# The last stage of a decoder layer with tokens as the stationary operand: 512 moving columns, seven of ten sums kept in PSUM

## The chip, the core and the metric

One core of one Trainium2 chip runs the whole kernel. The metric is the device time of one execution in microseconds, given as the median of several runs. PE is the matrix engine (PEld its weight loads), DVE the vector engine, ACT the scalar engine, POOL the general engine, which also issues the gathers of single rows, and SP the engine that issues most other transfers.

## The reference

A layer of a decoder for 1024 tokens of width 1024, in fp32: a gated mix of a convolution and stick-breaking attention, then cross-attention into 256 memory tokens, then the sub-layer that this change touches, a retrieval of single-neuron experts, and a final norm:

```python
expert = i1 * PEER_KEYS + i2                     # 16 of 16384 for each of 8 heads and each token
gate = jax.nn.softmax(best_v, axis=-1)
u = u_emb[e_blk]
a = jnp.einsum('bthkd,btd->bthk', u, h_blk)
act = (jax.nn.gelu(a) * g_blk)
out = jnp.einsum('bthk,bthkd->btd', act, v_emb[e_blk])
x = x + out
return rms_norm(x, norm_final_g)
```

## The kernel before

The kernel treats the 1024 tokens in two ways. For 640 tokens (`TD`, five tiles of 128, `ND`) the experts are computed densely: all 128 x 128 experts for all these tokens, with the gate zero where an expert was not picked. For the other 384 tokens (three tiles, `GT`) the picked rows of `u` and `v` are gathered. Both kinds run side by side in the last phase, `spread_value_phase`, and its value stage is what the change rewrites.

In the value stage the 128 keys of the first axis are taken in 32 groups of four (`E`, `NG`). The work for one group is this:

- SP loads, for each of the four keys, a tile of activations (`act`, 320 KB) and of gates (`graw`, 320 KB, in pieces of 512 bytes), and the group's 4 x 128 rows of `v` in four parts (`vraw`, 512 KB each). A buffer is loaded again as soon as the instruction that read it last is done.
- DVE multiplies activations by gates (`weigh`, line 2720). ACT rounds products and values to the PE's fast fp32 format (`weighted_high`, `values`), and DVE computes the rest that the rounding left (`split` and `low`, line 2653). So each operand has a high and a low part.
- PE multiplies in three passes (high by high, low by high, high by low; `three_pass`, lines 163 to 165). A tile of `v` is stationary, 128 keys by 128 channels, and tokens move, 384 or 256 at a time. For each of eight channel tiles and two token halves that is one job of four keys, so sixteen jobs and 192 products in a group.
- A job's sum goes to PSUM. Sums of the even channel tiles stay there through two jobs; the others pass through two banks, and DVE adds eight of the sixteen to `acc` in SBUF in each group (`add`, line 2730). `acc` starts from the residual `x`. PE waits for these adds before it uses the bank again.
- POOL gathers, for the 384 other tokens, twelve times 128 rows of `v` of 4 KB in each group (`fetch`, line 2670; twelve slots, `v_slots`), and DVE adds each, scaled, to `y` (`weigh_pick`, line 2740). A slot is fetched anew once its row was added.

The order on each engine is written out by hand. DVE's is a table of places among the sixteen jobs (`LOWS`, `PICKED`); SP's is a loop over groups in the order in which buffers come free. After the last group the sums are squared on ACT, added over channels by DVE and by a product with ones on PE, and scaled; then `acc` is stored in sixteen pieces and `y` in three.

Of the kernel before, what the change touches and what calls it, by code (L numbers as in the profile page):

```python
# [1783 lines left out]
def select_phase(nc, h_hi, h_lo, front, pairs, tiles, picks, tail_stored, x_out, pairs_in, a_out, x2t, u_stream, u_rows):  # L1784
# [7 lines left out]
    with Phase(nc, "select") as m:  # L1792
# [91 lines left out]
        def _(sync):  # L1884
            sync.dma_start(x_out[:, NC - 1], xT[:, NC - 1]).then_inc(x_stored, 16)
            u = 0
            for n, kind in enumerate(KINDS):
                for c in range(2):
                    x = 2 * n + c
                    if x + 4 < 2 * N:  # L1890
                        pr.load(sync, x + 4)
                    if x == 0:
                        sync.wait_ge(x_copied, GT)
                        sync.dma_start(x2t, picks.x[:]).then_inc(x2t_stored, 16)
                    if n == N - 2 and c == 0:
                        sync.dma_start(tiles.raw[0][:], u_stream[0]).then_inc(ahead_loaded, 16)
                    if kind is None:
                        sync.wait_ge(pr.read, 2 * x + 2)
                        sync.dma_start(a_out[u], pr.dense(c)).then_inc(pr.freed[c] if n < N - 1 else tail_stored, 16)
                        u += 1  # L1900
# [457 lines left out]
class Experts1:  # L2358
# [23 lines left out]
    def store(self, sync, tile0, n, h):  # L2382
        sync.wait_ge(self.gelu, 2 * n + h + 1)
        sync.dma_start(self.a_out[tile0 + n, :, DENSE[h]], self.out[h][n % 5][:]).then_inc(self.stored[h][n % 5], 16)
# [34 lines left out]
def spread_value_phase(nc, h_hi, h_lo, tiles, picks, tail_stored, h_hi_at, front, front_at, u_stream, a_out, g_out, x_in, v_stream, final_gain, out,  # L2419
# [9 lines left out]
    with Phase(nc, "spread") as m:  # L2429
# [28 lines left out]
        QC = NC // NQ  # L2458
        QG = 2 * QC
        SG = NQ * QG  # L2460
        AG = SG // 2
        KB = 1024
        acc = m.at("acc", [P, NC, TD], F32, h_hi_at)
        act = m.at("act", [P, E, TD], F32, front_at)
        vraw = m.at("vraw", [P, NQ, E, QC * P], F32, front_at + 16 * KB)
        vlo = [m.at(f"vlo{q}", [P, E, QC * P], F32R, front_at + (32 + 4 * q) * KB if q < 3 else gate2_at) for q in range(NQ)]
        x_first = m.at("x_first", [P, TD], F32, gate2_at + 4 * KB)
        graw = m.at("graw", [P, E, TD], F32, stage_at)
        vhi = m.at("vhi", [P, NQ, E, QC * P], F32R, stage_at + 16 * KB)
        ahi = [m.at(f"ahi{par}", [P, E, TD], F32R, at) for par, at in enumerate((stage_at + 32 * KB, h_hi_at + 32 * KB))]  # L2470
        alo = [m.at(f"alo{par}", [P, E, TD], F32R, at) for par, at in enumerate((stage_at + 32 * KB + 16 * TD, h_hi_at + 32 * KB + 16 * TD))]
        g_sb = m.at("gain", [P, NC], F32, tiles.at + 34 * 1024 + 256)
        ones = m.at("ones", [P, P], F32, tiles.at + 34 * 1024 + 288)
        VALUE = (384, 256)
        token_half = [slice(0, VALUE[0]), slice(VALUE[0], TD)]

        def product_of(k, h):

            q, turn = k // QC, k % QC
            if turn == 0:  # L2480
                return banks[:, q, 0:VALUE[0]] if h == 0 else banks[:, 4 + q // 2, q % 2 * 256:q % 2 * 256 + VALUE[1]]
            return banks[:, 6 + h, 0:VALUE[h]]

        sums = [banks[:, h, 0:VALUE[h]] for h in range(2)]
        LAST_MADE = (tuple(range(NC)), (0, 2, 1, 4, 3, 6, 5, 7))
        LAST_ADDED = (tuple(range(NC)), (0, 2, 1, 3, 4, 6, 5, 7))
# [9 lines left out]
        c_loaded, ones_made = m.sem("c_loaded"), m.sem("ones_made")  # L2496
        x_loaded = [m.sem(f"x_loaded{q}") for q in range(NQ)]
        a_loaded = [m.sem(f"a_loaded{e}") for e in range(E)]
        g_loaded = [m.sem(f"g_loaded{e}") for e in range(E)]
# [4 lines left out]
        o_done = m.sem("o_done", start=2 * SG)  # L2504
        added = m.sem("added", start=2)
        act_room, gate_room = act[:].rearrange("p e t -> p (e t)"), graw[:].rearrange("p e t -> p (e t)")

        def room(row, h, at, n=1):

            return row[:, TD * at + n * VALUE[0] * h:TD * at + n * VALUE[0] * h + n * VALUE[h]]  # L2510

        norms = [Rsqrt(m, f"norm{h}", VALUE[h], (room(gate_room, h, 0), room(act_room, h, 3), room(gate_room, h, 1))) for h in range(2)]
        square_of = [room(act_room, h, 0, 2).rearrange("p (b t) -> p b t", b=2) for h in range(2)]
        total_of = [room(act_room, h, 2) for h in range(2)]
        x_rest = m.sem("x_rest")
        squared = [m.sem(f"squared{h}") for h in range(2)]
        summed = [m.sem(f"summed{h}") for h in range(2)]
        sum_done = [m.sem(f"sum_done{h}") for h in range(2)]
        sum_read = [m.sem(f"sum_read{h}") for h in range(2)]
        y_made, out_stored = m.sem("y_made"), m.sem("out_stored")  # L2520
# [17 lines left out]
        def groups(eng, body, last, first=True):  # L2538
# [3 lines left out]
            with eng.Fori(0, NG // 2 - 1) as gg:  # L2542
                for par in range(2):
# [9 lines left out]
        y_sq = m.at("y_sq", [P, GT], F32, picks.small_at)  # L2553
# [5 lines left out]
        y_loaded, y_squared, y_read = m.sem("y_loaded"), m.sem("y_squared"), m.sem("y_read")  # L2559
        y_norm = Rsqrt(m, "y_norm", GT, [m.at(f"y_{what}", [P, GT], F32, picks.small_at + 32 * (i + 1))[:]  # L2560
                                         for i, what in enumerate(("mean", "inv", "rstd"))])
# [4 lines left out]
        def _(sync):  # L2566
            def load_tile(e, i, j):
                if j is not None:
                    sync.wait_ge(alo_made, j)
                sync.dma_start(act[:, e], a_out[i].rearrange("a p t -> (a p) t")).then_inc(a_loaded[e], 16)  # L2570

            def load_gates(e, i):
                sync.dma_start(graw[:, e].rearrange("p (n t) -> p n t", t=P),
                               g_out.rearrange("n p a t -> a p n t")[i].rearrange("a p n t -> (a p) n t")).then_inc(g_loaded[e], 16)

            def load_values(q, i, j):
                if j is not None:
                    sync.wait_ge(vlo_made, j)
                sync.dma_start(vraw[:, q], v_stream[i, q].rearrange("a p e n -> (a p) e n")).then_inc(v_loaded[q], 16)

            def beside(half):

                if half == -1:
# [3 lines left out]
                    for h in range(2):  # L2587
                        sync.dma_start(x_first[:, DENSE[h]], x_in[:, 1, H * h:H * h + HALF[h]]).then_inc(x_loaded[0], 16)
                    load_tile(0, ds(0, 1), None)
                    load_values(0, ds(0, 1), None)  # L2590
                if half == 3:
                    load_tile(1, ds(1, 1), None)
                if half == 4:
                    sync.wait_ge(stored, 16 * NS * ND)
                    load_gates(0, ds(0, 1))
                    load_gates(1, ds(1, 1))
                    for e in range(2, E):
                        load_tile(e, ds(e, 1), None)
                        load_gates(e, ds(e, 1))
# [14 lines left out]
            def load_sums(q):  # L2614
                for h in range(2):
                    part = slice(q * QC, q * QC + QC)
                    sync.dma_start(acc[:, part, DENSE[h]], x_in[:, part, H * h:H * h + HALF[h]]).then_inc(x_loaded[q], 16)

            load_sums(1)
            load_tile(0, ds(E, 1), 1)  # L2620
            load_gates(0, ds(E, 1))
            sync.dma_start(y[:], x2t).then_inc(y_loaded, 16)
            for e in range(1, E):
                if e + 1 < NQ:
                    load_sums(e + 1)
                load_tile(e, ds(E + e, 1), e + 1)
                load_gates(e, ds(E + e, 1))
            for q in range(NQ):
                load_values(q, ds(1, 1), q + 1)
            for h in range(2):  # L2630
# [471 lines left out]
```

## Time and profile before

| | |
|---|---|
| median of three runs | 4014.8 us (4000.76 to 4019.63) |
| the profiled execution | 4030.23 us |
| its span, first to last instruction | 4028.1 us |
| PE busy in the span | 3712.1 us, 92% |
| DVE busy | 3050.8 us, 76% |
| POOL busy | 1722.4 us, 43% |
| ACT busy | 1459.1 us, 36% |
| read from HBM | 726.96 MB |

Times in the profile are counted from the first instruction. The value stage fills about the last quarter of the span. A busy time is not a bound by itself: durations of products overlap, so the rate is read from the starts of successive instructions. The figure called DMA share is the mean of packets in flight over the 16 DMA engines and can be a little over 1.

### The profile page before, as it was taken

How to read it: one execution, taken by the hardware profiler on the slowest of the kernel's cores; microseconds unless marked ns; L12 is line 12 of the kernel's file. 1: busy time of each engine (PE TensorE's matmuls, PEld its weight loads, DVE VectorE, ACT ScalarE, POOL GpSimd, SP SyncE). 2: the span in 40 equal slices, each digit the busy share in tenths (PEclk: the TensorE clock that was granted, in tenths of full speed). 3: DMA queues.
4: the chain of work that ended last, by engine and by line, in shares of the span. 5: the costliest groups of instructions: out<-in, count | busy, mean ns of one | idle time of the engine just before them, and what ended most of it. 6: DMA issues, size and time to landing. Idle time of an engine off the chain costs nothing. (4 is left out here: it accounts for less than half of the span.)

```text
span 4028.1 us, 61931 instructions
## 1 busy us (share of the span) xinstructions
PE 3712.1 (92%) x21687; PEld 3283.1 (82%) x21687; DVE 3050.8 (76%) x5230; ACT 1459.1 (36%) x2548; POOL 1722.4 (43%) x1268
## 2 busy tenths in 40 slices
PE   6999999998899999889999999999887999999996
PEld 5766677666577886688888989998886999999996
DVE  5677776777753503379999998788755999999998
ACT  3455555566552423222222222224432222222222
POOL 2433444333222111015566554452214655677682
PEclk9999999998999999899999999999998999999998
DMA  2111111111343312148898887874569999999995
GB/s 88 45 49 52 53 37 53 43 53 53 121 176 132 116 47 80 73 155 304 289 344 322 322 317 281 299 308 167 223 243 350 389 387 391 375 372 356 392 367 202
DMA packets 314926, 848.44 MB, mean 211 GB/s; under 512 B 28624, under 2 KB 122064, under 8 KB 310736
## 3 DMA queue, kind: packets, MB, share of 16 engines
q1 hardware_dynamic: 201232, 400.92, 28.6%
q0 software_dynamic: 110592, 402.70, 26.5%
q10 hardware_dynamic: 2880, 41.94, 2.5%
q8 instruction: 129, 2.11, 0.2%
q14 instruction: 93, 0.76, 0.1%
HBM read 726.96 MB, written 118.49 MB: 210 GB/s over the span
## 5 line engine op out<-in xcount | busy, mean ns | idle before, releaser
L2670 POOL DMA_INDIRECT spread_vrow<-in_v_rows,spread_row_of x384 | 617.1, 1607 | 331.0 <-DVE spread_y L2740 214.0
L1919 POOL DMA_INDIRECT join_urow<-in_u_rows,select_row_now x384 | 513.7, 1338 | 513.6 <-DVE join_rows L2219 226.2
L163 PE MATMUL spread_banks<-spread_ahi,spread_vhi 128*128 128x384 f32 (+1 forms) x2048 | 640.6, 313 | 52.6 <-DVE spread_acc L2730 32.0
L163 PE MATMUL select_products<-h_hi,shared_pair_hi 128*128 128x256 f32 (+2 forms) x1856 | 609.3, 328 | 74.5 <-DVE shared_raw_low L1736 69.7
L164 PE MATMUL spread_banks<-spread_alo,spread_vhi 128*128 128x384 f32 (+1 forms) x2048 | 638.1, 312 | 0.0
L165 PE MATMUL spread_banks<-spread_ahi,spread_vlo 128*128 128x384 f32 (+1 forms) x2048 | 637.8, 311 | 0.0
L164 PE MATMUL select_products<-h_lo,shared_pair_hi 128*128 128x256 f32 (+2 forms) x1856 | 604.5, 326 | 0.0
L165 PE MATMUL select_products<-h_hi,shared_raw_low 128*128 128x256 f32 (+2 forms) x1856 | 604.1, 325 | 0.0
L163 PE MATMUL shared_carry<-shared_wide_hi,shared_w_hi 128*128 128x512 f32 x1408 | 558.8, 397 | 27.7 <-DVE shared_wide_lo L591 11.2
L164 PE MATMUL shared_carry<-shared_wide_lo,shared_w_hi 128*128 128x512 f32 x1408 | 553.8, 393 | 0.0
L165 PE MATMUL shared_carry<-shared_wide_hi,shared_w_lo 128*128 128x512 f32 x1408 | 553.3, 393 | 0.0
L196 POOL TENSOR_TENSOR shared_w_lo<-shared_w_raw,shared_w_hi 128x1024 fp32r<-128x1024 f32 x94 | 242.8, 2584 | 619.4 <-ACT shared_w_hi L192 568.3
L2740 DVE SCALAR_TENSOR_TENSOR spread_y<-spread_vrow,spread_coef_of,spread_y 128x1024 f32<-128x1024 f32 x384 | 481.6, 1290 | 17.3 <-DMA spread_vrow<-in_v_rows,spread_row_of 17.3
L2226 DVE SCALAR_TENSOR_TENSOR join_urow<-join_urow,join_picked_h 128x1024 f32<-128x1024 f32 x384 | 453.3, 1225 | 28.8 <-DMA join_urow<-in_u_rows,select_row_now 25.8
L163 PEld LDWEIGHTS spread_banks<-spread_ahi,spread_vhi 128*128 128x128 f32 x2048 | 393.3, 192 | 57.6 <-DVE spread_acc L2730 35.4
L163 PEld LDWEIGHTS select_products<-h_hi,shared_pair_hi 128*128 128x128 f32 x1856 | 359.6, 194 | 89.3 <-DVE shared_raw_low L1736 73.2
L164 PEld LDWEIGHTS spread_banks<-spread_alo,spread_vhi 128*128 128x128 f32 x2048 | 393.6, 192 | 0.1
L165 PEld LDWEIGHTS spread_banks<-spread_ahi,spread_vlo 128*128 128x128 f32 x2048 | 393.2, 192 | 0.0
L164 PEld LDWEIGHTS select_products<-h_lo,shared_pair_hi 128*128 128x128 f32 x1856 | 360.0, 194 | 11.3
L165 PEld LDWEIGHTS select_products<-h_hi,shared_raw_low 128*128 128x128 f32 x1856 | 359.0, 193 | 11.3
L163 PEld LDWEIGHTS shared_carry<-shared_wide_hi,shared_w_hi 128*128 128x128 f32 x1408 | 267.8, 190 | 90.5 <-issue 26.9
L642 DVE SCALAR_TENSOR_TENSOR front<-mix_u,mix_cwj,front 128x1024 f32<-128x1024 f32 x240 | 329.1, 1371 | 6.3 <-DVE mix_u L613 3.2
(305 smaller groups left out, 6713.2 us busy)
## 6 DMA issues: line engine op xcount, KB each, us to landing
spread_vraw<-in_peer_v SPq DMA_DIRECT2D x128, 512.0 KB, 11.7
shared_raw<-in_select_pairs SPq DMA_DIRECT2D x112, 512.0 KB, 6.7
gates<-spread_stage ACTq DMA_DIRECT2D x20, 2048.0 KB, 16.4
spread_act<-gelu_u SPq DMA_DIRECT2D x128, 320.0 KB, 9.2
spread_graw<-gates SPq DMA_DIRECT2D x128, 320.0 KB, 11.1
gelu_u<-front SPq DMA_DIRECT2D x100, 320.0 KB, 6.8
shared_w_raw<-in_w_mix SPq DMA_DIRECT2D x56, 512.0 KB, 3.5
shared_w_raw<-in_w_cross SPq DMA_DIRECT2D x32, 512.0 KB, 3.5
```

Of the source, the lines that this page charges most:

```text
L163: nc.tensor.matmul(out, whi, xhi, start=(first and i == 0), stop=False)
L164: nc.tensor.matmul(out, whi, xlo, start=False, stop=False)
L165: mm = nc.tensor.matmul(out, wlo, xhi, start=False, stop=(last and i == len(terms) - 1))
L196: self.nc.gpsimd.tensor_tensor(self.lo[:, slot], self.raw[:, slot], self.hi[:, slot].bitcast(F32), ALU.subtract).then_inc(self.lo_made, 1)
L642: nc.vector.scalar_tensor_tensor(out=ybuf[:, par], in0=u[:, par, t:t + T], scalar=cwj[:, par, t:t + 1], in1=ybuf[:, par], op0=ALU.mult, op ...
L1919: nc.gpsimd.indirect_dma_start(picks.slots[s][:], None, u_rows, bass.IndirectOffsetOnAxis(row_now[:, t, j:j + 1], 0)).then_inc(row_loaded[ ...
L2226: nc.vector.scalar_tensor_tensor(out=picks.slots[s][:], in0=picks.slots[s][:], scalar=1.0, in1=picks.h[:, t], op0=ALU.mult, op1=ALU.mult, ...
L2670: nc.gpsimd.indirect_dma_start(v_slots[s][:], None, v_rows, bass.IndirectOffsetOnAxis(row_of[:, par, t, j:j + 1], 0)).then_inc(row_loaded[ ...
L2740: nc.vector.scalar_tensor_tensor(out=y[:, t], in0=v_slots[s][:], scalar=coef_of[:, par, t, j:j + 1], in1=y[:, t], op0=ALU.mult, op1=ALU.ad ...
```

## The change

The product is turned round. Now a tile of weighted activations is stationary, four keys by 128 tokens, and `v` moves, 512 channels at a time. A group has ten jobs (five token tiles by two channel halves, `ORDER`) of twelve products each, so 120 products. Seven of the ten sums stand in seven PSUM banks through all 32 groups (`STANDING`). The other three share the eighth bank (`PASSING`), and DVE adds them to three small `acc` tiles. The residual comes in by a product with an identity matrix in the first group (`residual`), from five loads of 512 KB (`x_part`) in pieces of 512 bytes, one for each token tile.

Activations and gates are loaded for two keys at a time: `gelu_u` is laid out by key pairs, so that two keys' activations are one run of 5120 bytes in each partition, and gates come in pieces of 1024 bytes. The number of bytes is the same. The last steps change with the layout: squares are summed along the free axis by ACT, which also sums, the norm's factor is one number for each token, and the dense output is stored as rows of tokens.

```diff
-                        mm = three_pass(nc, product_of(q * QC + d, h),
-                                        [(vhi[:, q, e, dp], vlo[q][:, e, dp], ahi[par][:, e, hs], alo[par][:, e, hs])],
-                                        first=(e == 0 and (d == 1 or (opening and (h == 0 or q % 2 == 0)))), last=(d == 1 and e == E - 1))
+                    mm = three_pass(nc, room_of(t, n), [(ahi[par][:, e, tokens(t)], alo[par][:, e, tokens(t)], vhi[:, q, e % 2], vlo[q][:, e % 2])],
+                                    first=(first and e == 0), last=(last and e == E - 1))
...
+            def residual(t, n):
+                pe.wait_ge(x_loaded[t], 16)
+                for c in range(4):
+                    nc.tensor.matmul(room_of(t, n)[:, c * P:c * P + P], x_part[t][:, 4 * n + c], ident[:], start=(c == 0), stop=False)
...
+        ORDER = [(t, n) for n in range(2) for t in range(ND)]
+        LAST_ORDER = [(0, 0), (1, 0), (0, 1), (1, 1), (3, 0), (3, 1), (2, 0), (2, 1), (4, 0), (4, 1)]
+        STANDING = {(1, 0): 0, (1, 1): 1, (4, 0): 2, (4, 1): 3, (2, 0): 4, (0, 1): 5, (3, 1): 6}
+        PASSING = [(0, 0), (3, 0), (2, 1)]
...
-            LOWS = (7, 10, 14)
-            PICKED = (0, 1, 2, 3, 3, 4, 4, 5, 5, 6, 6, 6, 6, 8, 10, 10, 12)
+            ADDS = [ORDER.index(job) + 1 for job in PASSING]
+            WEIGHS, SPLITS, LOWS, NEXT_LOWS = (0, 2, 4, 7), (1, 3, 5, 8), (1, 2), (6, 7)
+            PICKED = (0, 1, 2, 3, 5, 6, 7, 8, 9, 10, 12)
```

The DVE's work just behind the start of its loop over groups. `spread_vrow` is a gathered row, `spread_y` the sum of the gathered tokens, `spread_acc` a sum of the dense ones. Before:

```order
L2720 TENSOR_TENSOR spread_act<-spread_act,spread_graw 128x640
L2728 REGISTER_ALU
L2730 TENSOR_TENSOR spread_acc<-spread_acc,spread_banks 128x384
L2739 REGISTER_ALU
L2740 SCALAR_TENSOR_TENSOR spread_y<-spread_vrow_23062,spread_coef_of,spread_y 128x1024
L2739 REGISTER_ALU
L2740 SCALAR_TENSOR_TENSOR spread_y<-spread_vrow_23063,spread_coef_of,spread_y 128x1024
L2723 ISA
L2653 TENSOR_TENSOR spread_alo_23055<-spread_act,spread_ahi_23053 128x640
L2728 REGISTER_ALU
L2730 TENSOR_TENSOR spread_acc<-spread_acc,spread_banks 128x256
L2720 TENSOR_TENSOR spread_act<-spread_act,spread_graw 128x640
```

After:

```order
L2741 SCALAR_TENSOR_TENSOR spread_y<-spread_vrow_23072,spread_coef_of,spread_y 128x1024
L2728 ISA
L2732 TENSOR_TENSOR spread_acc_23043<-spread_acc_23043,spread_banks 128x512
L2724 ISA
L2650 TENSOR_TENSOR spread_alo_23061<-spread_act,spread_ahi_23059 128x640
L2745 ISA
L2650 TENSOR_TENSOR spread_vlo_23050<-spread_vraw,spread_vhi 128x1024
L2740 REGISTER_ALU
L2741 SCALAR_TENSOR_TENSOR spread_y<-spread_vrow_23073,spread_coef_of,spread_y 128x1024
L2721 TENSOR_TENSOR spread_act<-spread_act,spread_graw 128x640
L2745 REGISTER_ALU
L2650 TENSOR_TENSOR spread_vlo_23051<-spread_vraw,spread_vhi 128x1024
```

Two of the adds stood within seven instructions and sixteen jobs brought eight in a group; now one stands here and three in a group, of 512 columns, while the twelve `spread_y` instructions stay.

SP's loop, its last part before (one key's activations and gates, then the four parts of `v`):

```order
L2570 ISA
L2570 DMA spread_act<-gelu_u 128x640
L2573 ISA
L2573 DMA spread_graw<-gates 128x5x128
L2579 ISA
L2579 DMA spread_vraw<-in_peer_v 128x1024
L2579 ISA
L2579 DMA spread_vraw<-in_peer_v 128x1024
L2579 ISA
L2579 DMA spread_vraw<-in_peer_v 128x1024
L2579 ISA
L2579 DMA spread_vraw<-in_peer_v 128x1024
```

After, from the loop's start:

```order
L2576 ISA
L2576 DMA spread_vraw<-in_peer_v 128x1024
L2575 REGISTER_ALU
L2576 ISA
L2576 DMA spread_vraw<-in_peer_v 128x1024
L2565 REGISTER_ALU
L2566 ISA
L2566 DMA spread_act<-gelu_u 128x1280
L2570 ISA
L2570 DMA spread_graw<-gates 128x5x256
L2575 REGISTER_ALU
L2576 ISA
```

The parts of `v` now go out in pairs between the loads of key pairs, and a group has eight loads where it had twelve.

PE, the turn from the first job of the stage to the second, before:

```order
L164 MATMUL spread_banks<-spread_alo_23055,spread_vhi 128x384
L165 MATMUL spread_banks<-spread_ahi_23053,spread_vlo_23046 128x384
L163 MATMUL spread_banks<-spread_ahi_23053,spread_vhi 128x256
L164 MATMUL spread_banks<-spread_alo_23055,spread_vhi 128x256
L165 MATMUL spread_banks<-spread_ahi_23053,spread_vlo_23046 128x256
```

After, where the four products with the identity stand ahead of each job of the first group:

```order
L163 MATMUL spread_banks<-spread_vhi,spread_ahi_23059 128x512
L164 MATMUL spread_banks<-spread_vlo_23049,spread_ahi_23059 128x512
L165 MATMUL spread_banks<-spread_vhi,spread_alo_23061 128x512
L2861 MATMUL spread_banks<-spread_ident,spread_x_part_23053 128x128 x4
L163 MATMUL spread_banks<-spread_vhi,spread_ahi_23059 128x512
L164 MATMUL spread_banks<-spread_vlo_23048,spread_ahi_23059 128x512
L165 MATMUL spread_banks<-spread_vhi,spread_alo_23061 128x512
L163 MATMUL spread_banks<-spread_vhi,spread_ahi_23059 128x512
```

So in the first group a job begins only when its `x_part` has landed; in the other groups these products are absent.

## Rows read from the trace of the kernel before

**Rows 1.** Stretches: bounds, length, busy PE, PEld, DVE, ACT, POOL, clock, DMA, GB/s.

```profile
3114.00:3128.00 14.00, 14.00 (x98) 14.00 (x97) 12.53 (x15) 2.86 (x3) 5.21 (x5) 1.00 1.07 367
3128.00:3142.00 14.00, 14.00 (x98) 14.00 (x96) 14.00 (x17) 3.88 (x7) 10.77 (x7) 1.00 1.03 406
```

**Rows 2.** Timeline (start, duration) of PE, value stage: where four blocks begin.

```profile
3152.77 0.34 PE L163 MATMUL spread_banks<-spread_ahi,spread_vhi 128*128 128x384 f32 x1
...
3156.93 0.28 PE L163 MATMUL spread_banks<-spread_ahi,spread_vhi 128*128 128x256 f32 x1
...
3159.80 0.34 PE L163 MATMUL spread_banks<-spread_ahi,spread_vhi 128*128 128x384 f32 x1
...
3180.90 0.34 PE L163 MATMUL spread_banks<-spread_ahi,spread_vhi 128*128 128x384 f32 x1
```

**Rows 3.** Timeline of DVE, value stage, instructions in a row.

```profile
3640.58 1.24 DVE L2653 TENSOR_TENSOR spread_vlo<-spread_vraw,spread_vhi 128x1024 fp32r<-128x1024 f32 x1
3641.71 0.43 DVE L2730 TENSOR_TENSOR spread_acc<-spread_acc,spread_banks 128x256 f32<-128x256 f32 x1
3642.04 3.69 DVE L2740 SCALAR_TENSOR_TENSOR spread_y<-spread_vrow,spread_coef_of,spread_y 128x1024 f32<-128x1024 f32 x3
3645.63 0.84 DVE L2720 TENSOR_TENSOR spread_act<-spread_act,spread_graw 128x640 f32<-128x640 f32 x1
3646.36 0.57 DVE L2730 TENSOR_TENSOR spread_acc<-spread_acc,spread_banks 128x384 f32<-128x384 f32 x1
3646.83 1.30 DVE L2740 SCALAR_TENSOR_TENSOR spread_y<-spread_vrow,spread_coef_of,spread_y 128x1024 f32<-128x1024 f32 x1
```

**Rows 4.** Timeline of PE, mixer stage, two products twelve apart.

```profile
899.36 0.39 PE L163 MATMUL shared_carry<-shared_wide_hi,shared_w_hi 128*128 128x512 f32 x1
...
902.08 0.39 PE L163 MATMUL shared_carry<-shared_wide_hi,shared_w_hi 128*128 128x512 f32 x1
```

**Rows 5.** Timeline of POOL, value stage, row fetches; idle before in brackets.

```profile
3182.34 0.94 POOL L2670 DMA_INDIRECT spread_vrow<-in_v_rows,spread_row_of  x1 [0.31 <-issue]
3184.68 1.20 POOL L2670 DMA_INDIRECT spread_vrow<-in_v_rows,spread_row_of  x1 [1.41 <-DVE spread_y L2740]
...
3501.70 3.09 POOL L2670 DMA_INDIRECT spread_vrow<-in_v_rows,spread_row_of  x1 [0.30 <-issue]
3505.10 2.83 POOL L2670 DMA_INDIRECT spread_vrow<-in_v_rows,spread_row_of  x1 [0.31 <-issue]
```

**Rows 6.** Timeline of DVE at the moments of these fetches.

```profile
3182.60 3.66 DVE L2740 SCALAR_TENSOR_TENSOR spread_y<-spread_vrow,spread_coef_of,spread_y 128x1024 f32<-128x1024 f32 x3
...
3503.86 0.59 DVE L2730 TENSOR_TENSOR spread_acc<-spread_acc,spread_banks 128x384 f32<-128x384 f32 x1
...
3506.99 0.46 DVE L2730 TENSOR_TENSOR spread_acc<-spread_acc,spread_banks 128x256 f32<-128x256 f32 x1
```

**Rows 7.** Timeline of PE, one wait inside the value stage.

```profile
3559.86 0.69 PE L163 MATMUL spread_banks<-spread_ahi,spread_vhi 128*128 128x384 f32 x1 [3.95 <-DVE spread_acc L2730]
```

**Rows 8.** Timeline of DVE, a wait ahead of that one.

```profile
3552.19 1.28 DVE L2740 SCALAR_TENSOR_TENSOR spread_y<-spread_vrow,spread_coef_of,spread_y 128x1024 f32<-128x1024 f32 x1 [1.79 <-DMA spread_vrow<-in_v_rows,spread_row_of]
```

**Rows 9.** Timeline of PE, first product of the value stage.

```profile
3036.91 0.66 PE L163 MATMUL spread_banks<-spread_ahi,spread_vhi 128*128 128x384 f32 x1 [3.32 <-ACT spread_vhi L2916]
```

**Rows 10.** Timelines of PE, DVE and SP: last group and end.

```profile
3962.80 0.34 PE L163 MATMUL spread_banks<-spread_ahi,spread_vhi 128*128 128x384 f32 x1
...
4009.20 0.41 PE L165 MATMUL spread_banks<-spread_ahi,spread_vlo 128*128 128x256 f32 x1
...
4017.10 3.25 DVE L2790 SCALAR_TENSOR_TENSOR spread_acc<-spread_acc,spread_gain,spread_graw 128x256 f32<-128x256 f32 x8
...
4021.42 1.77 SPq L2647 DMA_DIRECT2D picked_out<-spread_y  x3
```

**Rows 11.** DMA issues of the page: count, KB each, median us to landing.

```profile
spread_act<-gelu_u SPq DMA_DIRECT2D x128, 320.0 KB, 9.2
spread_graw<-gates SPq DMA_DIRECT2D x128, 320.0 KB, 11.1
```

More of the change, by code:

```diff
@@ L2464, in spread_value_phase @@
         act = m.at("act", [P, E, TD], F32, front_at)
[L2465 to L2469, printed above, removed]
+        vraw = m.at("vraw", [P, NQ, 2, H], F32, front_at + 16 * KB)
@@ L2503, in spread_value_phase @@
         ahi_made, alo_made = m.sem("ahi_made"), m.sem("alo_made")
[L2504 to L2520, printed above, removed]
+        o_done = m.sem("o_done", start=2 * JOBS)
+        added = m.sem("added")
+        squared = m.sem("squared")
+        mean_made = [m.sem(f"mean_made{i}") for i in range(3)]
+        scaled = m.sem("scaled")
+        out_stored = m.sem("out_stored")
         def halves(tt):
@@ L2749, in _ @@
                 split(0, 0, e)
[L2750 to L2761 removed]
+            low(0, 0)
@@ new lines, in _, with body @@
+            low(0, 1)
+            def body(g, par):
+                opening = isinstance(g, int) and g == 0
+                picked_by = FIRST_PICKED if opening else PICKED
+                for w in range(JOBS):
+                    if w in ADDS:
+                        add(g, ADDS.index(w))
+                    if w in WEIGHS:
+                        weigh(g + 1, 1 - par, WEIGHS.index(w))
+                    if w in SPLITS:
+                        split(g + 1, 1 - par, SPLITS.index(w))
+                    if w in LOWS:
+                        low(g, 2 + LOWS.index(w))
+                    if w in NEXT_LOWS:
+                        low(g + 1, NEXT_LOWS.index(w))
+                    if opening and w == 2:
@@ new lines, in body @@
+                ready = []
+                for w, (t, n) in enumerate(ORDER):
+                    passing = (t, n) in PASSING
+                    if passing and not (opening and w == 0):
+                        pe.wait_ge(added, g * NP + PASSING.index((t, n)))
+                    if opening:
+                        residual(t, n)
+                    job(g, par, t, n, ready, w, first=passing and not opening, last=passing)
+            def last(g, par):
+                ready = []
+                for w, (t, n) in enumerate(LAST_ORDER):
+                    passing = (t, n) in PASSING
+                    if passing:
+                        pe.wait_ge(added, g * NP + PASSING.index((t, n)))
+                    job(g, par, t, n, ready, w, first=passing, last=True)
```

416 lines of the change are left out of this document (190 added, 226 removed).

## Prediction

> **What bounds the kernel now.** I read the table of stretches first, then the starts of successive instructions on PE, DVE and POOL, because durations overlap. The change touches only the value stage and what follows it: from 3036.91 [rows 9] to the end of the span at 4028.1, 991 us. All else is left alone and I take it as unchanged.
>
> Inside the stage three things run at nearly the same rate, and the reader should see how close they stand. PE: a group is four blocks like the first, 24 products of 384 columns in 4.16 us (0.173 each) and 24 of 256 in 2.87 us (0.120 each), and the next group starts 28.13 us after the last [rows 2]. DVE: from start to start a gathered row takes 1.197 us, a `low` 1.13, a `weigh` 0.73, an add of 384 columns 0.47 and of 256 columns 0.33 [rows 3]; a `split` has the size of a `weigh`. Twelve rows, four `low`, eight of `weigh` and `split` and eight adds are 14.36 + 4.52 + 5.84 + 3.20 = 27.9 us. DMA: its share stands at 1.03 to 1.07 in both halves of a group, so it never rests [rows 1]. A group moves 12 x 524 KB of rows, 4 x 524 KB of `v` and 8 x 328 KB of activations and gates, 11.0 MB, and 28 us at the mean of 367 and 406 GB/s carry 10.9. So PE sets the pace with 28.13, DVE follows with 0.2 us to spare, and DMA just keeps up.
>
> On top come losses. From the start of the fourth group to that of the last, 28 groups, 810.0 us pass [rows 2, 10]; 28 x 28.13 is 787.6, so 22 us are lost in the middle. They are three episodes of one kind: DVE waits for gathered rows that came late, some 2 us at a time [rows 8], and then PE waits for DVE's add, 3.95 us [rows 7]; there are three such waits of 4 to 5 us. Why rows are late is in POOL's timeline. A fetch takes 0.94 us when nothing hinders it, but 3.09 and 2.83 us in the stretch ahead of an episode, and each of these ends 0.93 us after the start of an add on DVE (3503.86 + 0.93, 3506.99 + 0.94) [rows 5, 6]. The add is the only DVE instruction here with one operand in SBUF and the other in PSUM. When DVE has no gap, POOL gets one fetch through for each add, eight in 28 us where twelve are wanted. In the good stretches a fetch also gets in between two `spread_y` instructions (1.20 us, with three in a row and no add) [rows 5, 6].
>
> The first three groups take 115.9 us (3036.91 to 3152.77) [rows 2, 9], 31 us over their due, while the buffers fill. The last group and the end take 65.3 us from 3962.80 [rows 10].
>
> **The change part by part.** *Products.* 192 of 146.5 ns on average become 120 of 512 columns. Twelve such products of the mixer stage take 2.72 us, 0.2267 each [rows 4], so 120 take 27.2 us: 0.93 us less than 28.13. The columns are the same; what goes is 72 times the 13 ns that each product takes beyond its columns at 2.4 GHz.
>
> *Adds.* Eight adds (3.20 us) become three of 512 columns. From 0.33 and 0.47 I go on to 0.61 each, 1.8 us. DVE needs 26.5 us a group, and its slack against 27.2 grows from 0.2 to 0.7 us. PE waits for an add at three places; each has two jobs or more (5.4 us) between the sum and its bank's next use, against one or two short jobs before.
>
> *Loads.* Bytes stay. In the half group with the small pieces 14 us move 367 GB/s, in the other 406 [rows 1]: at the higher rate the 5.14 MB of the first would take 12.7 us, so about 1.3 us a group go to the pieces of 512 and 2560 bytes. With pieces twice as large about half of it, 0.7 us, should go: DMA needs some 27.4 us a group. I take 27.4 us for the period, the largest of the three. The ends: 27.2 (PE alone) and 28.13 (pieces cost nothing, DMA stays the bound). Over 29 groups that is -21 us, between -27 and 0.
>
> By the Trainium skill, "DMA: Bandwidth & Descriptors", Specifications, pieces reach the line rate from 512 bytes up. By that the larger pieces give nothing and the period stays near 28.1, the first rival below; the two rates of the trace speak against it.
>
> *Buffers.* A pair of keys is loaded only when the second of them has been split, and is wanted about seven jobs later, 17 us on, where one key had 23. Activations land after 9.2 and gates after 11.1 us at the median [rows 11]; 328 KB more of each at half the DMA's rate add 1.7 us apiece, so some 14. That is covered, by 3 us.
>
> *The losses in the middle.* DVE now has slack, so it waits for PE in every group, and a DVE that waits lets fetches in. Against this there are three adds instead of eight. I take 8 of the 22 us as staying: -14, between -22 and a price that is the third rival.
>
> *Start.* In the first group PE needs all five `x_part` by its fifth job. Ahead of the last of them SP has 5.5 MB in its queue and POOL 6.3 MB, about 31 us at 385 GB/s; so the fifth job starts near 3068 and the group ends near 3087, much as now. The 40 small products with the identity have plain fp32 operands, which no row here prices; between the 0.120 us of 256 columns and the 0.227 of 512 they are 5 to 9 us, half of them behind waits. The loss of 31 us comes from filling buffers and stays: -3, between -10 and +10.
>
> *Last group and end.* Before, the last group took PE 46.4 us (3962.80 to 4009.20), 18 more than 28.13, since it waited for DVE's adds, and the last store was issued at 4021.42 after DVE's last instruction, with the three of `y` behind sixteen others [rows 10]. Now DVE's last work is two `low`, three adds, twelve rows, ten scalings of 512 columns and three of 1024: 2.3 + 1.8 + 14.4 + 6.5 + 3.6, and some 7 us of short norm steps and their waits, 36 us from the group's start. A store of 256 KB behind it ends some 5 us later: 41 to 44 us instead of 65.3. I take -22, between -16 and -25.
>
> **Sum.** -21 - 14 - 3 - 22 = -60 us against this execution's own 4030.2, so 3970. That execution is 15 us over the median of the runs; in proportion the median becomes 4014.8 x 0.985 = 3955.
>
> **The rivals.** *The steady pace does not change.* DMA stays at 28.1 us a group whatever the pieces are, and PE's gain becomes waiting. Then only the end, the start and a few of the losses are won: -30, 3985. For it speaks that DMA never rests now; against it the two rates.
>
> *Row fetches starve.* This one is slower. The change takes away five of the eight adds, the one place where a fetch always gets through. If DVE has no gaps, three or four fetches get through in a group where twelve are needed; the twelve slots are used up in one and a half groups, and an episode of 7.5 us (22.4 by three) follows each time: 19 episodes, 142 us, minus the 68 won elsewhere (21, 22 of old losses, 3, 22): +74, 4088. It decides where fewer than about eight fetches in a group get through. For it: rows 5 and 6. Against it: fetches also slip in ahead of `spread_y`, twelve times a group, and DVE waits in every group. The Trainium skill, "SBUF — State Buffer", Who interferes with whom, says that a DVE instruction with two SBUF inputs contends with a POOL instruction that reads SBUF and one with at most one does not; by that rule POOL's free places fall from eight to three, which is this rival. The trace agrees in the slow stretches, but not in the good ones.
>
> *The start costs more than it hides.* The five `x_part` come late behind full queues and the identity products lie open, +25 at the start: 3983.
>
> **How the numbers follow.** The forecast 3955 has 0.55; the unchanged pace (3985) 0.20; starving fetches (4088) 0.17; the dear start (3983) 0.08. About 0.5% can be told from no change here, so below 3995 is faster and above 4035 slower. The first two and the start lie below with some spill: faster 0.75, same 0.09, slower 0.16. The range takes the forecast's bounds down to 3925 (27.2 us a group, no losses, the best start and end) and on the other side the two smaller gains and a half starved middle: 4030.
>
> **What would show it.** Starts of PE's 512-column products 0.227 us apart, ten jobs in 27.2 to 27.5 us; a higher rate of DMA in the half group with gates; a last group without waits of PE and an end 41 to 44 us after it began. Fetches of 3 us back to back and DVE waiting for rows in most groups would show starvation. A period of 28 us with DMA never at rest would show the first rival. The prediction falls if fetches wait for the missing adds, or if loads of key pairs land later than 17 us after they were issued and DVE waits for them.

## The result and the profile after

The changed kernel takes 3957.2 us (median of four runs, 3953.9 to 3962.8) where the old one takes 4015.5 (4000.8 to 4019.6): a ratio of 0.9861, 95% interval 0.9842 to 0.9879, so 1.4% faster. The profiled execution took 3962.84 us with a span of 3960.7, the slowest of the four; the old one's profiled execution took 4030.23.

PE first, in the timeline (start, duration): the first products of groups 2, 3, 4 and 31, counted from 0, which answer to [rows 2, 10].

```profile
3130.29 0.39 PE L163 MATMUL spread_banks<-spread_vhi,spread_ahi 128*128 128x512 f32 x1
...
3157.49 0.39 PE L163 MATMUL spread_banks<-spread_vhi,spread_ahi 128*128 128x512 f32 x1
...
3184.69 0.39 PE L163 MATMUL spread_banks<-spread_vhi,spread_ahi 128*128 128x512 f32 x1
...
3920.17 0.40 PE L163 MATMUL spread_banks<-spread_vhi,spread_ahi 128*128 128x512 f32 x1
```

A group takes 27.20 us (28.13 before), 120 products of 0.2267. From group 3 to group 31 it is 762.7 us for 28 groups, 1.1 over 28 x 27.20; before, it was 810.0, 22.4 over its due. Up to group 23 every group takes 27.20. From group 24 on they take 27.28 to 27.49, because the first product of a group starts up to 0.17 us late; it waits for an add of DVE to free its bank. The last product of group 27 and the first of group 28, 0.40 us apart instead of 0.23:

```profile
3837.70 0.39 PE L165 MATMUL spread_banks<-spread_vhi,spread_alo 128*128 128x512 f32 x1
3838.10 0.47 PE L163 MATMUL spread_banks<-spread_vhi,spread_ahi 128*128 128x512 f32 x1
```

The stretches (bounds, length, busy PE, PEld, DVE, ACT, POOL, clock, DMA, GB/s), one group and then two pieces of 14 us, which answer to [rows 1]:

```profile
3402.30:3429.50 27.20, 27.20 (x122) 22.52 (x121) 26.47 (x27) 7.03 (x10) 18.03 (x13) 1.00 1.03 402
3402.30:3416.30 14.00, 14.00 (x63) 11.62 (x62) 13.27 (x14) 3.65 (x6) 8.41 (x7) 1.00 1.04 403
3416.30:3430.30 14.00, 14.00 (x63) 11.58 (x63) 14.00 (x15) 3.38 (x4) 10.42 (x7) 1.00 1.03 401
```

DMA now moves 401 to 403 GB/s in both pieces, where it alternated between 367 and 406. With PE at its own floor of 27.20 us, 402 is what PE asks for and so a lower bound of what DMA can move here. Its share says that it still never rests. How near the edge it is, two more views tell: the page's DMA issues (count, KB each, median us to landing), which answer to [rows 11], and what DVE waited for in the steady part (us in total, times, longest).

```profile
spread_act<-gelu_u SPq DMA_DIRECT2D x64, 640.0 KB, 10.1
spread_graw<-gates SPq DMA_DIRECT2D x64, 640.0 KB, 14.7
```

```profile
DVE spread_act L2721 <- DMA spread_graw<-gates: 7.4, 17, 0.7
```

Gates land after 14.7 us at the median and are wanted after some 17 by the forecast. In the steady part they take 12.1 to 17.5, eight of 56 loads more than 17, and 17 times DVE waits for them, 0.7 us at most. PE does not feel it up to group 23; the late starts from group 24 on make up the 1.1 us.

The end, in the timelines of PE, DVE and SP, which answers to [rows 10]: the last product, DVE's last instructions, the last stores.

```profile
3947.24 0.39 PE L165 MATMUL spread_banks<-spread_vhi,spread_alo 128*128 128x512 f32 x1
...
3956.00 1.41 DVE L2803 SCALAR_TENSOR_TENSOR spread_made<-spread_banks,spread_norm_rstd,spread_gain_b 128x512 f32<-128x512 f32 x2
...
3956.78 0.99 SPq L2644 DMA_DIRECT2D out<-spread_made  x2
```

The last group takes 27.1 us on PE (46.4 before), and 13.5 more pass to the end of the span (18.9 before).

The start, in PE's timeline (the idle time before, and what ended it, in brackets), in stretches, and in PE's timeline again, where nothing waits:

```profile
3061.94 2.07 PE L2861 MATMUL spread_banks<-spread_ident,spread_x_part 128*128 128x128 f32 x8 [10.83 <-DMA spread_x_part<-x]
...
3064.24 0.63 PE L164 MATMUL spread_banks<-spread_vlo,spread_ahi 128*128 128x512 f32 x1
3064.66 0.63 PE L165 MATMUL spread_banks<-spread_vhi,spread_alo 128*128 128x512 f32 x1
...
3073.05 2.04 PE L2861 MATMUL spread_banks<-spread_ident,spread_x_part 128*128 128x128 f32 x8 [4.80 <-DMA spread_x_part<-x]
...
3081.19 1.16 PE L2861 MATMUL spread_banks<-spread_ident,spread_x_part 128*128 128x128 f32 x8 [2.25 <-DMA spread_x_part<-x]
```

```profile
3042.00:3056.00 14.00, 9.11 (x40) 7.33 (x40) 6.53 (x8) 3.50 (x7) 8.99 (x8) 0.79 0.94 328
3056.00:3070.00 14.00, 6.31 (x20) 5.07 (x20) 3.64 (x4) 0.16 (x1) 5.02 (x6) 0.60 1.03 402
3070.00:3084.00 14.00, 8.70 (x36) 7.29 (x37) 0.79 (x2) 0.00 (x0) 1.87 (x2) 0.76 1.05 380
3084.00:3103.00 19.00, 19.00 (x105) 16.43 (x105) 18.29 (x18) 3.67 (x6) 12.17 (x9) 1.00 0.95 334
```

```profile
3084.73 0.39 PE L165 MATMUL spread_banks<-spread_vhi,spread_alo 128*128 128x512 f32 x1
3084.96 1.05 PE L2861 MATMUL spread_banks<-spread_ident,spread_x_part 128*128 128x128 f32 x8
3085.77 0.48 PE L163 MATMUL spread_banks<-spread_vhi,spread_ahi 128*128 128x512 f32 x1
```

The first group takes 60.2 us, because three of the five `x_part` come late, 17.9 us of waits. Some 8 us are the products with the identity, and some 7 are lost at the start and behind the first two of these waits, where products start 0.42 to 0.43 us apart instead of 0.23: the granted clock of these stretches is 0.79, 0.60 and 0.76, a mix of its two levels, 1.2 and 2.4 GHz. The next group runs without a wait. The two profiled executions compare like this:

| part | before | after | difference | forecast |
|---|---|---|---|---|
| first product of the stage at | 3036.9 | 3042.9 | +6.0 | 0 |
| first three groups | 115.9 | 114.6 | -1.2 | -3 |
| next 28 groups at their pace | 28 x 28.13 | 28 x 27.20 | -26.0 | -21 (29 groups) |
| lost in these 28 | 22.4 | 1.1 | -21.3 | -14 |
| last group and end | 65.3 | 40.5 | -24.8 | -22 |
| sum | | | -67.4 | -60 |

The +6.0 stands ahead of the stage: in the profiled executions of this study the stage starts between 3031 and 3043 in kernels with the change and its start, and between 3033 and 3043 in those with the old one, so an effect of the change is not seen in it.

### The profile page after: what moved, and what is told of

Same layout as the page of the kernel before. It is cut to its first block and busy times, and to the rows that moved or that the text cites. A ratio compares the mean times of both kernels' runs of the same rounds, so it can differ in the third digit from the quotient of the medians.

```text
span 3960.7 us, 56702 instructions
## 1 busy us (share of the span) xinstructions
PE 3675.0 (93%) x19459; PEld 3096.9 (78%) x19459; DVE 2995.8 (76%) x5043; ACT 1450.2 (37%) x2552; POOL 1688.5 (43%) x1269
## 3 DMA queue, kind: packets, MB, share of 16 engines
q1 hardware_dynamic: 151440, 400.90, 28.2%
## 5 line engine op out<-in xcount | busy, mean ns | idle before, releaser
L1919 POOL DMA_INDIRECT join_urow<-in_u_rows,select_row_now x384 | 523.3, 1363 | 506.7 <-DVE join_rows L2219 218.6
L2670 POOL DMA_INDIRECT spread_vrow<-in_v_rows,spread_row_of x384 | 574.2, 1495 | 325.3 <-DVE spread_y L2741 230.1
L163 PE MATMUL spread_banks<-spread_vhi,spread_ahi 128*128 128x512 f32 x1280 | 501.2, 392 | 0.0
L164 PE MATMUL spread_banks<-spread_vlo,spread_ahi 128*128 128x512 f32 x1280 | 499.8, 390 | 0.0
L165 PE MATMUL spread_banks<-spread_vhi,spread_alo 128*128 128x512 f32 x1280 | 499.6, 390 | 0.0
L163 PEld LDWEIGHTS shared_carry<-shared_wide_hi,shared_w_hi 128*128 128x128 f32 x1408 | 267.4, 190 | 91.0 <-issue 27.8
L1732 ACT ACTIVATE shared_pair_hi<-shared_raw 128x1024 fp32r<-128x1024 f32 x112 | 118.8, 1060 | 553.6 <-DMA shared_raw<-in_select_pairs 546.9
L165 PEld LDWEIGHTS shared_carry<-shared_wide_hi,shared_w_lo 128*128 128x128 f32 x1408 | 267.0, 190 | 56.9
L164 PEld LDWEIGHTS shared_carry<-shared_wide_lo,shared_w_hi 128*128 128x128 f32 x1408 | 267.6, 190 | 53.2 <-issue 0.5
## 6 DMA issues: line engine op xcount, KB each, us to landing
spread_graw<-gates SPq DMA_DIRECT2D x64, 640.0 KB, 14.7
```

The lines of the kernel that those rows point to most:

```text
L163: nc.tensor.matmul(out, whi, xhi, start=(first and i == 0), stop=False)
L164: nc.tensor.matmul(out, whi, xlo, start=False, stop=False)
L165: mm = nc.tensor.matmul(out, wlo, xhi, start=False, stop=(last and i == len(terms) - 1))
L1732: self.nc.scalar.activation(self.hi[:, s], self.raw[:, s], ACT.Copy).then_inc(self.hi_made, 1)
L1919: nc.gpsimd.indirect_dma_start(picks.slots[s][:], None, u_rows, bass.IndirectOffsetOnAxis(row_now[:, t, j:j + 1], 0)).then_inc(row_loaded[ ...
L2670: nc.gpsimd.indirect_dma_start(v_slots[s][:], None, v_rows, bass.IndirectOffsetOnAxis(row_of[:, par, t, j:j + 1], 0)).then_inc(row_loaded[ ...
```

## The experiments

Times are medians of at least four runs where a ratio is given; ratios are to the old kernel on the same chip, with 95% intervals.

**Two parts, each alone.** The changed kernel with the loads of one key at a time again:

```diff
-                sync.dma_start(graw[:, j].rearrange("p n e t -> p n (e t)"),
-                               g_out.rearrange("n p (a e) t -> a p n (e t)", e=2)[i].rearrange("a p n t -> (a p) n t")).then_inc(g_loaded[j], 16)
+                for e in range(2):
+                    sync.dma_start(graw[:, j, :, e],
+                                   g_out.rearrange("n p (a e) t -> e a p n t", e=2)[e][i].rearrange("a p n t -> (a p) n t")).then_inc(g_loaded[j], 16)
```

and the same for `act`.

> The changed kernel with activations and gates loaded one key at a time again, in pieces of 2560 and 512 bytes, each buffer still freed by pairs; the bytes are the same. Theory of the prediction (small pieces cost DMA time): a group needs about 28 us of DMA at 389 GB/s, PE waits, period 27.8 to 28.1 us, time 3975 to 3983. Rival (389 GB/s was only what the old kernel asked for, 10.94 MB in 28.13 us, and DMA could do more): period 27.2 to 27.3 us, DMA again near 402 GB/s, time 3955 to 3962.

Measured: 3989.1 us, 0.9942 (0.9916 to 0.9968), a little more than the theory allowed. Stretch of one group, and the waits of DVE and PE in the steady part:

```profile
3406.30:3433.60 27.30, 27.30 (x121) 22.55 (x121) 26.76 (x28) 7.03 (x10) 19.12 (x12) 1.00 1.05 388
```

```profile
DVE spread_act L2723 <- DMA spread_graw<-gates: 31.2, 23, 2.3
...
PE spread_banks L163 <- DVE spread_acc L2734: 17.9, 14, 2.1
```

DMA stays between 388 and 390 GB/s in nine groups. After four groups, which live on full buffers, PE begins to wait: 29 groups take 818.0 us (3125.38 to 3943.40), 28.21 each. The chain reads off the two rows: gates late, DVE's `weigh` waits, the add queued behind it is late, and PE waits for its bank. So the turned products, with fewer adds but the old piece sizes, give nothing to the pace.

The old kernel with the loads by key pairs alone (the same `load_tiles` and `load_gates` as in the change):

> The old kernel with the loads by key pairs alone: pieces of 5120 and 1024 bytes, old products, old adds, old end. Theory (the three episodes in the middle come from DVE having no gaps, the loads have no part in it): period 28.13 us, episodes of 4 to 5 us stay, time 4005 to 4015. Rival (rows come late because DMA is short): no episode, 28 groups in 788 us instead of 810, time 3990 to 3995.

Measured: 4003.4 us, 0.9988 (0.9965 to 1.0012). Stretches of two groups and DMA issues:

```profile
3319.60:3347.70 28.10, 28.10 (x194) 28.10 (x193) 28.06 (x33) 7.18 (x10) 16.28 (x12) 1.00 1.03 400
3347.70:3375.90 28.20, 28.20 (x195) 28.20 (x194) 28.15 (x33) 7.19 (x10) 16.29 (x12) 1.00 1.02 387
```

```profile
spread_act<-gelu_u SPq DMA_DIRECT2D x64, 640.0 KB, 7.0
spread_graw<-gates SPq DMA_DIRECT2D x64, 640.0 KB, 10.2
```

PE's pace is 28.13 us in every group; twice the bytes land sooner than half of them did [rows 11]. DMA has air, and nobody uses it. The larger loads alone give nothing to the pace either. Neither forecast was met as a whole: this profile has no episode, against the theory, and the time did not fall to the rival's 3990 to 3995.

**Which of the loads.** Only the gates, then only the activations, by single keys (the diff above for one of them):

> The changed kernel with only the gates loaded one key at a time, in pieces of 512 bytes; activations stay in pieces of 5120. Theory (pieces of 512 bytes are what costs DMA time): DMA at 389 GB/s, period about 28.1 us, time 3982 to 3990, as in the run with both small. Rival (a rule by which 512 bytes reach the line rate; then the activations or the number of transfers cost it): DMA at 402 GB/s, period 27.2 to 27.3, time 3955 to 3963.

> The changed kernel with only the activations loaded one key at a time, in pieces of 2560 bytes; gates stay in pieces of 1024. Theory (the gates' small pieces alone cost DMA time): DMA at 402 GB/s, period 27.2 to 27.3 us, time 3955 to 3963. Rival (the number of transfers or the shorter activations cost it): period 27.7 to 28.1 us, time 3970 to 3985.

Measured: 3981.3 us (0.9927, 0.9911 to 0.9944) for small gates, 3961.1 (0.9882, 0.9863 to 0.9900) for small activations. Some two groups of each, gates first, and behind the second PE's only wait in its steady part:

```profile
3400.00:3456.00 56.00, 54.35 (x240) 44.55 (x239) 54.04 (x56) 13.99 (x20) 35.43 (x24) 1.00 1.05 391
```

```profile
3400.00:3456.00 56.00, 56.00 (x249) 46.36 (x248) 54.99 (x56) 13.99 (x20) 37.75 (x24) 1.00 1.04 399
```

```profile
PE spread_banks L163 <- DVE spread_acc L2733: 4.3, 4, 1.7
```

The period is 28.03 us (29 groups in 813.0) with gates of 512 bytes and 27.43 (795.4) with activations of 2560, against 27.24 (789.9) with neither. So the step from 512 to 1024 bytes is worth 0.79 us a group, that from 2560 to 5120 some 0.19, and together they make the 0.97 of the first run. The 0.19 rests on the periods of single profiles; the times of the change (0.9861) and of this run (0.9882) do not differ beyond their intervals. The first run meets its theory; the second lies between its theory and its rival. The number of transfers is the same in both of these runs, so it is not what makes 0.79 of one and 0.19 of the other.

The records of single DMA packets in the traces of the change and of these three runs, from 3300 to 3700 us, point at the same cause. A packet of 512 bytes takes 29 to 30 ns on average and one of 1024 takes 47 to 48; one of 2560 takes 106 and one of 5120 takes 201; the 4096 of a gathered row take 165 to 166. For the 1.31 MB of gates in a group, spread over 16 engines, that is 0.9 us less with the larger pieces, and for the same bytes of activations 0.2 us, near the measured 0.79 and 0.19.

**Starving fetches.** Twelve small DVE instructions more in each group, one ahead of each `spread_y`, with two operands in SBUF or with one:

```diff
+            def extra(s):
+                nc.vector.tensor_tensor(spare[:, s], x_part[2][:, 0, 0:W], x_part[2][:, 1, 0:W], ALU.add)
```

> The changed kernel with twelve more DVE instructions in each group from the second on, one ahead of each gathered row's sum: an add of two operands in SBUF, 64 columns, whose result nobody reads; some 1.4 us of DVE work a group, so DVE needs about 28.0 us and has no gaps. Theory of the starving rival (without gaps a fetch gets through only at the three adds and now and then elsewhere): DVE waits for rows, mean period 29 us or more, time above 4010. Rival (fetches get in ahead of the sums in any case): DVE sets the pace alone, period 28.0 to 28.2 us, time 3978 to 3988.

> The same as the run with two inputs, but each of the twelve extra DVE instructions is a copy of 64 columns with one operand in SBUF, of about the same length. Theory (an instruction with one SBUF operand lets a fetch in): fetches of about 1 us, no DVE wait for rows, period set by DVE alone, 27.9 to 28.2 us, time 3975 to 3988. Rival (only a gap on DVE lets a fetch in): as slow as the run with two inputs.

Measured: 3990.8 us (0.9954, 0.9936 to 0.9972) with two inputs and 3985.6 (0.9940, 0.9923 to 0.9958) with one. DVE sets the pace in both, 28.66 and 28.40 us a group in the steady part, and waits for no row in either. The pace is longer than I expected since DVE still waits 0.4 us a group for ACT ahead of a `split`; so there was a gap, and the rival's condition was not met. The next run removes it:

```diff
+                        if not opening and s in (3, 9):
+                            extra(s)
...
-            WEIGHS, SPLITS, LOWS, NEXT_LOWS = (0, 2, 4, 7), (1, 3, 5, 8), (1, 2), (6, 7)
+            WEIGHS, SPLITS, LOWS, NEXT_LOWS = (0, 2, 4, 7), (2, 4, 6, 9), (1, 2), (6, 7)
```

> The changed kernel with two wide DVE instructions more in each group from the second on, adds of two SBUF operands of 512 columns whose result nobody reads (about 0.6 us each), and each split one place later, so that DVE does not wait for ACT ahead of it. DVE needs some 27.8 us in a group of 27.2, three adds, no gap left. Theory of the starving rival (a fetch needs a gap or an add): DVE waits for rows, fetches of 3 us in a row, period 29 us or more, time above 4000. Rival (fetches get in ahead of the sums of gathered rows even without gaps): no DVE wait for rows, period 27.7 to 28.2 us, time 3970 to 3987.

Measured: 3974.0 us, 0.9910 (0.9887 to 0.9932). One group in the stretches, the only wait of DVE in the steady part, and timelines of POOL and DVE in that group:

```profile
3281.50:3309.30 27.80, 27.77 (x121) 22.39 (x121) 27.80 (x30) 7.03 (x10) 18.66 (x11) 1.00 1.03 394
```

```profile
DVE spread_act L2723 <- DMA spread_graw<-gates: 7.5, 9, 2.3
```

```profile
3291.74 2.62 POOL L2672 DMA_INDIRECT spread_vrow<-in_v_rows,spread_row_of  x1 [1.18 <-DVE spread_y L2743]
...
3304.29 3.66 POOL L2672 DMA_INDIRECT spread_vrow<-in_v_rows,spread_row_of  x1 [3.67 <-issue]
```

```profile
3291.59 0.82 DVE L2652 TENSOR_TENSOR spread_alo<-spread_act,spread_ahi 128x640 fp32r<-128x640 f32 x1
3292.33 1.22 DVE L2652 TENSOR_TENSOR spread_vlo<-spread_vraw,spread_vhi 128x1024 fp32r<-128x1024 f32 x1
3293.46 1.28 DVE L2743 SCALAR_TENSOR_TENSOR spread_y<-spread_vrow,spread_coef_of,spread_y 128x1024 f32<-128x1024 f32 x1
...
3307.05 1.28 DVE L2743 SCALAR_TENSOR_TENSOR spread_y<-spread_vrow,spread_coef_of,spread_y 128x1024 f32<-128x1024 f32 x1
```

DVE is busy for all 27.80 us of the group, with three adds. These two long fetches pass over the `low` at 3292.33 and others like it and end 0.90 us after the start of the next `spread_y` (3293.46, 3307.05). No row is late. With this code neither a gap nor an add is needed; the rival is refuted for it. The 28 groups take 785.7 us, 28.06 each; two of them, one behind the other, take 31.0 and 30.2, and DVE's longest wait for gates, 2.3 us, stands in the first.

The profile of the change itself says the same. From 3180 to 3900 us, 187 of 318 fetches took more than 1.15 us. 157 of these end 0.89 to 0.93 us after the start of a `spread_y`, 30 as long after that of a `low` of 1024 columns, and none after an add's. In the old kernel's first profile, from 3170 to 3950, there were 216 such fetches: 131 end so after an add and 63 after a `spread_y`, nearly all of the 63 where it directly follows another. So when the adds went, the places where fetches get through moved; what moves them is not shown.

**The episodes of the old kernel.** First DVE with more slack:

```diff
-                nc.vector.scalar_tensor_tensor(out=y[:, t], in0=v_slots[s][:], scalar=coef_of[:, par, t, j:j + 1],
-                                               in1=y[:, t], op0=ALU.mult, op1=ALU.add).then_inc(picked, 1)
+                n = D // 2 if s == SV - 1 else D
+                nc.vector.scalar_tensor_tensor(out=y[:, t, 0:n], in0=v_slots[s][:, 0:n], scalar=coef_of[:, par, t, j:j + 1],
+                                               in1=y[:, t, 0:n], op0=ALU.mult, op1=ALU.add).then_inc(picked, 1)
```

> The old kernel with the last of the twelve gathered rows of each group added only by half (512 of 1024 columns; the other half is left out), so that DVE has about 0.6 us more slack in a group; all transfers stay. Theory (no gaps on DVE, so fetches starve now and then): the episodes go, every group 28.13 us, time 3990 to 3995. Rival (DMA is short, or something else holds the fetches): the episodes stay, time 4010 to 4015.

Measured: 4008.7 us, 0.9995 (0.9982 to 1.0009), no difference; in its profile 28 groups take 788.1 us, without an episode. A profile without episodes and a median that stays do not fit well, though the profiled execution (4003.1) was the fastest of ten, so three kernels were profiled once more:

> The old kernel once more, for a second profile of it. If the three episodes of its first profile are chance events of an execution, their number differs: 0 to 3, each about 6.5 us, on a base near 4005. If they belong to the program, they stand again in the same groups (17, 23 and 28).

> The old kernel with half of one gathered row in twelve left out of the sums, once more for a second profile. Theory (DVE without gaps is what starves fetches): again no episode. Rival (its first profile was clean by chance): episodes as in the old kernel.

> The old kernel with loads by key pairs alone, once more for a second profile. If larger pieces keep rows from being late, again no episode and DMA below its ceiling; if its first profile was clean by chance, one to three episodes of about 6.5 us.

Measured: 4011.0, 4014.9 and 4005.9 us, one run each. The old kernel, the first products of groups 0, 3 and 31:

```profile
3039.55 0.41 PE L163 MATMUL spread_banks<-spread_ahi,spread_vhi 128*128 128x384 f32 x1 [4.03 <-ACT spread_vhi L2916]
...
3155.08 0.34 PE L163 MATMUL spread_banks<-spread_ahi,spread_vhi 128*128 128x384 f32 x1
...
3944.10 0.34 PE L163 MATMUL spread_banks<-spread_ahi,spread_vhi 128*128 128x384 f32 x1
```

That is 789.0 us for the 28 groups that took 810.0 in its first profile, and no episode in any of the three. So the episodes do not belong to the program: they differ between executions, or between chips, for the chip of the first profile is not known. At 4011.0 this clean execution lies near the median of seven others on its chip (4009.3), while 4030.2 lies above all other times of the old kernel (3997.5 to 4026.4). What sets an episode off stays open: the profiles with more slack on DVE and with larger loads had none, but neither had the second one of the old kernel, and one of the ten runs with larger loads, not profiled, took 4036.4 us, 23 more than the next.

**The start.** The products with the identity in the second group, and the loads of the second group ahead of four of the residuals:

```diff
-                    if opening:
+                    if second:
                         residual(t, n)
```

> The changed kernel with the products with the identity in the second group instead of the first, and four of the five residual loads queued behind the loads of the second group. Theory (the 60 us of the first group are a matter of order: PE waits for residuals that stand behind rows in the queues): the first two groups take 75 to 80 us instead of 87, time 3945 to 3950. Rival (DMA volume sets the start, the wait only moves on): first two groups 85 to 90 us, time 3954 to 3960.

Measured: 3961.9 us, 0.9887 (0.9861 to 0.9912), no gain over the change. The first two groups take 92.4 us (3030.09 to 3122.53) where the change takes 87.4, more than even the rival said. The 29 groups behind them take 27.25 us each, so the change's pace comes again in a second profile. PE's waits in the first two:

```profile
PE spread_banks L2859 <- DVE spread_acc L2730: 9.8, 1, 9.8
PE spread_banks L2859 <- DMA spread_x_part<-x: 5.2, 1, 5.2
PE spread_banks L2859 <- DVE spread_acc L2728: 4.6, 1, 4.6
PE spread_banks L163 <- DVE spread_vlo L2648: 4.1, 1, 4.1
```

The first group shrinks to 36.0 us and the second grows to 56.4: the wait moves on. In the change, the stretches from 3042 to 3103 hold 359 GB/s on average, 21.9 MB; at the steady 402 these would take 54.4 us instead of 61. So at that rate some 7 us could come from a better order there.

## Why the prediction was right, and where not

*The pace* was forecast at 27.4 us and is 27.24; 29 groups give -26 instead of -21. The floor of PE (27.2 from 0.2267 us a product) [rows 4] was exact. The term that was mis-sized is the loads: I guessed that half of 1.3 us, 0.7, would go with larger pieces. It is 0.97 or more, since PE now sets the pace, and 0.79 of it are the gates alone. That was the narrow part of this change: with the activations' 0.19 left out, gates come late now and then and PE waits (27.43).

*The first rival*, an unchanged pace, is what happens when the loads are left as they were: 28.21 us a group. So of the two readings of [rows 1] mine was right. By the Trainium skill, "DMA: Bandwidth & Descriptors", Specifications, pieces of 512 bytes reach the line rate; the trace does not agree here, and the measurement decides: 391 GB/s with gates in pieces of 512 bytes, where PE waited for them, and 402 with 1024, where it did not; 29 ns for a packet of 512 bytes and 47 for one of 1024.

*The losses in the middle* were forecast at -14 and came out at -21 between the two profiles. But this step failed in another way: it took the three episodes of one execution for the kernel's usual cost. Between the clean execution of the old kernel and the change's profile this term is under 1 us (1.4 against 1.1). From the clean execution to the change's profile, counted from the stage's first product to the end of the span, 969.3 us become 917.8: -26.3 in the 28 groups, -24.3 in the last group and the end, -0.9 in the first three, -51.5 together. Without its -14 the forecast says -46 there, and with it -60. The medians lie 58.3 apart, where 59.8 was forecast; the parts account for 51.5 of that, and for the other 7 us no profile shows a cause. So the faster pace and the cheaper end came as foreseen and for the reasons given, but that the forecast of the median is only 2 us off is in part luck: the -14 for episodes, which the clean execution does not have, covered what the parts leave open.

*The second rival*, starving fetches, fell on its main premise, that without gaps an add is the only sure place. In the run without gaps the fetches get in at `spread_y`. The Trainium skill, "SBUF — State Buffer", Who interferes with whom, says that a DVE instruction with two SBUF inputs contends with a POOL instruction that reads SBUF. The trace agrees for the `low` that a fetch passed over, but not for the 30 fetches that got in at a `low`, nor for `spread_y`, which has two SBUF inputs as well and a coefficient. Why `spread_y` did not help in the slow stretches of [rows 5, 6] is not shown.

*The start* was forecast at -3 and is -1.2, by another path than I described: the fifth job starts at 3082 instead of 3068, and the two groups behind it run clean. The identity products fit the bounds: four of them add 0.81 us between two products 1.04 us apart (0.23 without them), 8 us in all ten jobs at that pace. The lower clock behind the waits, some 7 us, was not in the forecast. The third rival, a dear start, did not come; the one other order that was tried only moved the wait.

*Last group and end*: 40.5 us, forecast 41 to 44. DVE ends 37.2 us after the group's start (36 forecast). Here 19.3 of the 24.8 us come from PE no longer waiting for DVE's adds, and 5.4 from the shorter finish.

*Buffers*: gates were forecast to land after 14 us with 3 to spare, and land after 14.7 at the median. That is the median of all: eight of 56 in the steady part took more than 17, so there was no spare. The sign by which the prediction was to fall, DVE waiting for loads of key pairs later than 17 us, showed in these, but at 0.7 us at most it cost next to nothing.

## What to carry to other kernels

When several resources run within a few per cent of each other, a change pays only if it lifts all of them. Here shorter products alone and larger loads alone each left the pace at 28.1 to 28.2 us, and together they gave 27.2; where DVE was given 27.8 us of work, a group took 27.8. So cost each resource's floor for itself and take the largest. And before a loss in one profile becomes a term of a sum, compare that execution's time with the other runs: a time above all of them may hold events that a second profile does not show.

## What the runs showed of the hardware

- With a DMA share of 1.03 to 1.05 the rate depends on the pieces: 388 GB/s with 512 and 2560 bytes, 391 with 512 and 5120, 399 with 1024 and 2560, and at least 402 with 1024 and 5120, the other traffic (rows of 4 KB, `v`) unchanged. A packet of 512 bytes moves 17 bytes a ns, one of 1024 moves 21 to 22, one of 2560 moves 24 and one of 5120 moves 25 to 26.
- A POOL fetch that waits beside a DVE that never rests gets through at a `spread_y`, although that reads two SBUF operands: it ends 0.90 us after that start, as it ended 0.93 and 0.94 after an add's in [rows 5, 6]. With copies of one SBUF input ahead of each `spread_y` there was no wait for rows either.
- A small DVE instruction of 64 columns is recorded with 0.2 us. With twelve of them a group took 28.40 to 28.66 us instead of 27.24, 0.4 of it DVE's wait for ACT.
